# First product of a long kernel: weights on a second queue, products by factor, x turned one half ahead

## What was changed

ScalarE's own queue now loads the gains and the first 512 columns of half 0; SyncE's queue loads the other 512 of half 0, and `out_stored` counts the added transfer. In halves 0 to 3 (`FIRST_STEPS`), ScalarE and VectorE split the weights in two pieces of 512, and TensorE orders its matmuls by factor, with the next part of x turned between the two feature chunks of the half (`first_product`). In halves 4 to 7 the product has its old order, and the part of x for half s + 1 is turned behind product s. On ScalarE and VectorE part f of x now stands ahead of the split of half f. The matmuls ahead of the first turn go from 6 to 4, with one more behind it.

```diff
--- before.py
+++ after.py
@@ -112,7 +112,8 @@
 
 M_PW, M_WA, M_WX, M_COLS = 0, 4 * 512, 4 * 512 + 4 * P, 4 * 512 + 8 * P
 PREP = 32
-FIRST_WARM = 6
+FIRST_WARM = 4
+FIRST_STEPS = 4
 
 
 def releases():
@@ -419,10 +420,11 @@
 
             x_part(0)
             sp.dma_start(cst[:, C_ID:C_ID + P], consts1[:, C_ID:C_ID + P]).then_inc(set_loaded, 16)
-            sp.dma_start(kept[:, :, :], kept1).then_inc(set_loaded, 16)
-            for slot in range(RING):
+            sp.dma_start(raw[:, 0, 512:HALF], weights[0][:, 512:HALF]).then_inc(raw_loaded[0], 16)
+            for slot in range(1, RING):
+                x_part(slot)
                 sp.dma_start(raw[:, slot, :], weights[slot]).then_inc(raw_loaded[slot], 16)
-                x_part(slot + 1)
+            x_part(RING)
             for f in range(RING + 1, 8):
                 x_part(f)
             with sp.Fori(1, n_halves // RING) as r:
@@ -436,7 +438,7 @@
                 sp.wait_ge(out_copied2 if g % 2 else out_copied, g // 2 + 1)
                 t, c = g % 2, slice(512 * (g // 2), 512 * (g // 2) + 512)
                 sp.dma_start(out[t * P:t * P + P, c], out_rows[:, t, c]).then_inc(out_stored, 16)
-            sp.wait_ge(out_stored, 8 * 16)
+            sp.wait_ge(out_stored, 9 * 16)
 
 
         @block.gpsimd
@@ -653,16 +655,26 @@
             def layer_start(l):
                 u = UNITS1 * l
                 if l == 0:
+                    act.dma_start(kept[:, :, :], kept1).then_inc(set_loaded, 16)
+                    act.dma_start(raw[:, 0, 0:512], weights[0][:, 0:512]).then_inc(out_stored, 16)
                     act.wait_ge(const_set, 2)
                     act.activation(small[:, 90:91], U[:, 0, 0:1], ACT.Copy)
+                    act.wait_ge(out_stored, 16)
+                    act.activation(w_hi[:, 0, 0:512], raw[:, 0, 0:512], ACT.Copy).then_inc(first_hi, 1)
                     act.wait_ge(set_loaded, 32)
+                    act.wait_ge(hT_turned, 1)
+                    act.activation(hT[0][:, 0, :], work[:, 0, 0:SEQ], ACT.Copy, scale=kept[:, 0, 0:1]).then_inc(first_hi, 1)
+                    act.activation(hT[0][:, 1, :], work[:, 0, SEQ:2 * SEQ], ACT.Copy, scale=kept[:, 0, 1:2]).then_inc(hT_hi, 1)
                     act.wait_ge(raw_loaded[0], 16)
-                    act.activation(w_hi[:, 0, 0:512], raw[:, 0, 0:512], ACT.Copy).then_inc(first_hi, 1)
-                    h_hi(l, 0)
                     act.activation(w_hi[:, 0, 512:HALF], raw[:, 0, 512:HALF], ACT.Copy).then_inc(hi_ready, 1)
                     for f in range(1, 8):
-                        split(u, f, f + 1)
                         h_hi(l, f)
+                        if f < FIRST_STEPS:
+                            act.wait_ge(raw_loaded[f], 16)
+                            act.activation(w_hi[:, f, 0:512], raw[:, f, 0:512], ACT.Copy).then_inc(first_hi, 1)
+                            act.activation(w_hi[:, f, 512:HALF], raw[:, f, 512:HALF], ACT.Copy).then_inc(hi_ready, 1)
+                        else:
+                            split(u, f, f + 1)
                 else:
                     split(u, 0, 6)
                     h_hi(l, 6)
@@ -1165,8 +1177,16 @@
                     dve.tensor_tensor(w_lo[:, 0, 512:HALF], raw[:, 0, 512:HALF], w_hi[:, 0, 512:HALF], ALU.subtract)\
                         .then_inc(split_ready, 1)
                     for f in range(1, 8):
-                        split(u, f, f + 1)
                         h_lo(l, f)
+                        if f < FIRST_STEPS:
+                            dve.wait_ge(first_hi, f + 2)
+                            dve.tensor_tensor(w_lo[:, f, 0:512], raw[:, f, 0:512], w_hi[:, f, 0:512], ALU.subtract)\
+                                .then_inc(first_lo, 1)
+                            dve.wait_ge(hi_ready, f + 1)
+                            dve.tensor_tensor(w_lo[:, f, 512:HALF], raw[:, f, 512:HALF], w_hi[:, f, 512:HALF], ALU.subtract)\
+                                .then_inc(split_ready, 1)
+                        else:
+                            split(u, f, f + 1)
                 else:
                     split(u, 3, 6)
                     h_lo(l, 6)
@@ -1832,13 +1852,38 @@
 
         @block.tensor
         def _(pe):
-            def product(u, stat, s, b, early=False):
+            def first_product(s):
 
                 for kk in range(2):
-                    if early and kk == 0:
-                        pe.wait_ge(first_lo, 1)
-                    elif early or kk == 0:
-                        pe.wait_ge(split_ready, HALVES * u + s + 1)
+                    kc = 2 * s + kk
+                    hi, lo = (w[:, s % RING, 512 * kk:512 * kk + 512] for w in (w_hi, w_lo))
+                    if kk:
+                        pe.wait_ge(hT_hi, s + 1)
+                        pe.wait_ge(hi_ready, s + 1)
+                    else:
+                        pe.wait_ge(first_hi, s + 2)
+                        if s:
+                            pe.wait_ge(hT_hi, s + 1)
+                    for t in range(NT):
+                        pe.matmul(acc[:, t, :], hT[0][:, kc, t * P:t * P + P], hi, start=(kc == 0), stop=False)
+                    if kk:
+                        pe.wait_ge(split_ready, s + 1)
+                    else:
+                        pe.wait_ge(first_lo, s + 1)
+                    for t in range(NT):
+                        pe.matmul(acc[:, t, :], hT[0][:, kc, t * P:t * P + P], lo, start=False, stop=False)
+                    pe.wait_ge(hT_lo, s + 1)
+                    for t in range(NT):
+                        ins = pe.matmul(acc[:, t, :], hT[1][:, kc, t * P:t * P + P], hi, start=False, stop=False)
+                    if kk == 0:
+                        turn_h(0, s + 1)
+
+                ins.then_inc(split_free[s % RING], 1)
+
+            def product(u, stat, s, b):
+
+                pe.wait_ge(split_ready, HALVES * u + s + 1)
+                for kk in range(2):
                     kc = 2 * s + kk
                     for t in range(NT):
                         token = slice(t * P, t * P + P)
@@ -1850,14 +1895,14 @@
 
                 ins.then_inc(acc_ready if s == HALVES - 1 else split_free[s % RING], 1)
 
-            def halves(u, stat, a, b, parts=None, early=False):
+            def halves(u, stat, a, b, parts=None):
 
                 for s in range(a, b):
                     if parts is not None:
 
                         sem_, before = parts
                         pe.wait_ge(sem_, before + s + 1)
-                    product(u + s // HALVES, stat, s % HALVES, s // HALVES, early)
+                    product(u + s // HALVES, stat, s % HALVES, s // HALVES)
 
             def turn_h(l, f):
 
@@ -1882,13 +1927,16 @@
                         pe.matmul(work[:, 3, 0:256], U[:, 0, 0:P], U[:, 1, :], start=True, stop=True)
                     pe.wait_ge(set_loaded, 32)
                     turn_h(l, 0)
-                    turn_h(l, 1)
+                    pe.matmul(work[:, 3, 0:256], U[:, 0, 0:P], U[:, 1, :], start=True, stop=True)
 
                 pe.wait_ge(qk_evac, m["n"])
                 for s in range(8):
-                    halves(u, hT, s, s + 1, (hT_lo, 8 * l), l == 0 and s == 0)
-                    if l == 0 and s < 6:
-                        turn_h(l, s + 2)
+                    if l == 0 and s < FIRST_STEPS:
+                        first_product(s)
+                    else:
+                        halves(u, hT, s, s + 1, (hT_lo, 8 * l))
+                        if l == 0 and s + 1 < 8:
+                            turn_h(l, s + 1)
                     if l and s == 1:
                         turn_h(l, 6)
                         turn_h(l, 7)
```

## What the kernel has to compute

```python
def reference(x, norm_gain, w_in, ...):
    x = first_block(x, norm_gain, w_in, ...)      # 2 layers of hybrid_layer
    return second_block(x, meta_tokens_2, ...)    # 2 layers of another kind

def rms_norm(x, gain):
    xf = x.astype(jnp.float32)
    y = xf * lax.rsqrt(jnp.mean(xf * xf, axis=-1, keepdims=True) + RMS_EPS)
    return (y * gain.astype(jnp.float32)).astype(x.dtype)

def hybrid_layer(x, layer_idx, norm_gain, w_in, ...):
    h = rms_norm(x, norm_gain)                    # x: 1 x 256 x 2048
    proj = jnp.einsum('bsd,de->bse', h, w_in)     # w_in: 2048 x 20480
    (da_q, da_k, da_v, da_z, sb_q, sb_k, sb_v, sb_z,
     gate_a, gate_b) = split_columns(proj)
    ...
    return x + jnp.einsum('bsd,de->bse', y, w_out)
```

## The kernel as it stood

| what | before |
|---|---|
| time, median of 3 runs (lowest to highest) | 3240.41 us (3240.16 to 3240.66) |
| profiled execution: its time, its span | 3240.36 us, 3238.6 us |
| TensorE matmul busy | 3216.9 us (99%) |
| TensorE's share of the chain that ended last | 97% |
| ScalarE, VectorE, GpSimd busy | 52%, 62%, 15% |
| TensorE busy in 0 to 10 us, in 10 to 20 us, in 20 to 30 us | 7.32, 10.00, 10.00 us |
| start of one turn of x to the start of the next | 14.96 to 18.15 us |
| 3210 to 3215 us: TensorE busy, granted clock | 4.49 us, 1.00 |
| 3215 to 3220 us: TensorE busy, granted clock | 0.42 us, 0.81 |
| 3220 to 3225 us: TensorE busy, granted clock | 1.97 us, 0.50 |

### Its profile

The page is one execution under the profiler, slowest core; times in us unless marked ns, Lnnn a source line. Parts: engine busy times, 40 slices in busy tenths (PEclk is TensorE's granted clock), DMA queues, the critical chain, the costliest instruction groups (busy, mean ns, idle before and its releaser), DMA issues.

```text
span 3238.6 us, 48317 instructions
## 1 busy us (share of the span) xinstructions
PE 3216.9 (99%) x17394; PEld 2786.3 (86%) x17394; DVE 2017.3 (62%) x2305; ACT 1677.7 (52%) x2350; POOL 501.8 (15%) x424
## 2 busy tenths in 40 slices
PE   9999999999999999999999999999999999999998
PEld 7888888888888888888888888888889999999997
DVE  6667655545544455666655555544559887788866
ACT  5445455555444445445555555444446566465654
POOL 4544500000000003544500000000001000100000
PEclk9999999999999999999999999999999999999998
DMA  7555555555555555555555555555564444544443
GB/s 245 172 171 182 175 169 175 175 168 172 191 191 193 192 198 181 172 173 182 174 176 168 175 171 168 193 190 196 191 208 156 156 144 150 176 164 152 148 156 112
DMA packets 157148, 566.90 MB, mean 175 GB/s; under 512 B 17536, under 2 KB 19728, under 8 KB 156752
## 3 DMA queue, kind: packets, MB, share of 16 engines
q1 hardware_dynamic: 155680, 558.00, 52.1%
q0 software_dynamic: 1344, 7.16, 0.6%
HBM read 562.99 MB, written 2.10 MB: 174 GB/s over the span
## 4 chain that ended last, share of the span: by engine, by line
PE 97%; DVE 1%; POOL 1%; ACT 1%; issue 0%; POOLq 0%; ACTq 0%; DVEq 0%
PE acc L1847 23%; PE acc L1849 23%; PE acc L1848 23%; PE acc L2180 6%; PE acc L2181 6%; PE acc L2182 6%; PE work L1910 1%; PE work L2243 1%; PE work L2151 0%; PE work L2154 0%; PE work L2155 0%; PE work L2210 0%; PE work L2271 0%; PE work L1967 0%; PE work L1918 0%; PE work L1921 0%
## 5 line engine op out<-in xcount | busy, mean ns | idle before, releaser
L1145 DVE TENSOR_TENSOR w_lo<-raw,w_hi 128x1024 fp32r<-128x1024 f32 x1055 | 1399.7, 1337 | 987.7 <-ACT w_hi L630 858.0
L630 ACT ACTIVATE w_hi<-raw 128x1024 fp32r<-128x1024 f32 x831 | 873.4, 1057 | 902.7 <-PE acc L1849 897.1
L1847 PE MATMUL acc<-w_hi,hT_hi 128*128 128x512 f32 x2560 | 1013.6, 396 | 1.2 <-DVE hT_lo L1151 1.2
L1849 PE MATMUL acc<-w_hi,hT_lo 128*128 128x512 f32 x2560 | 998.0, 390 | 0.0
L1848 PE MATMUL acc<-w_lo,hT_hi 128*128 128x512 f32 x2560 | 996.6, 389 | 0.0
L1849 PEld LDWEIGHTS acc<-w_hi,hT_lo 128*128 128x128 f32 x2560 | 480.5, 188 | 102.6
L1847 PEld LDWEIGHTS acc<-w_hi,hT_hi 128*128 128x128 f32 x2560 | 480.9, 188 | 96.2 <-issue 1.4
L1848 PEld LDWEIGHTS acc<-w_lo,hT_hi 128*128 128x128 f32 x2560 | 481.3, 188 | 95.5
L644 ACT ACTIVATE w_hi<-raw 128x1024 fp32r<-128x1024 f32 x224 | 236.0, 1055 | 268.2 <-PE acc L2182 259.7
L2180 PE MATMUL acc<-h_hi,w_hi 128*128 128x272 f32 (+1 forms) x1088 | 318.5, 293 | 0.0
L2181 PE MATMUL acc<-h_lo,w_hi 128*128 128x272 f32 (+1 forms) x1088 | 311.9, 287 | 0.0
(11 more groups left out here) (362 smaller groups left out, 3794.6 us busy)
## 6 DMA issues: line engine op xcount, KB each, us to landing
raw<-weights SPq DMA_DIRECT2D x1056, 512.0 KB, 3.4
mat<-mats POOLq DMA_DIRECT2D x2, 1536.0 KB, 8.5
X<-x_in SPq DMA_DIRECT2D x8, 256.0 KB, 7.4
out<-out_rows SPq DMA_DIRECT2D x8, 256.0 KB, 2.5
par<-params POOLq DMA_DIRECT2D x2, 640.0 KB, 6.0
cst<-consts POOLq DMA_DIRECT2D x1, 704.0 KB, 6.2
cst<-consts POOLq DMA_DIRECT2D x1, 552.0 KB, 5.0
ropeC<-rope POOLq DMA_DIRECT2D x2, 256.0 KB, 6.6
```

What stands on the lines that cost most here:

```text
L630: act.activation(w_hi[:, slot, :], raw[:, slot, :], ACT.Copy).then_inc(hi_ready, 1)
L1145: dve.tensor_tensor(w_lo[:, s % RING, :], raw[:, s % RING, :], w_hi[:, s % RING, :], ALU.subtract)\
L1847: pe.matmul(o, stat[0][:, kc, token], hi, start=(kc == 0), stop=False)
L1849: ins = pe.matmul(o, stat[1][:, kc, token], hi, start=False, stop=(kc == KC - 1))
```

## On the chip

Run time went up by 0.58%.

The changed kernel takes 3258.88 us (median of 6 runs, 3256.35 to 3262.92) where the kernel before takes 3240.47 (3240.16 to 3240.92): ratio 1.0058, 95% interval 1.0047 to 1.0068, so 18.4 us slower. The profiled execution took 3262.92 us, the longest of the six, over a span of 3261.1 us; that of before spanned 3238.6, so the trace has 22.5 us to explain.

A forecast was written before the change was run, and what follows sets the result against it. TensorE was taken to bound the kernel, on 97% of the chain. Losses of 10.2, 2.0 and 2.7 us less 2.8 gained made 12.1 us slower: 3253 us, 8 times in 10 between 3248 and 3261.

The forecast's parts named there:

- The direction: Whole kernel: slower by over 0.2%, chance 0.88; within 0.2%, 0.09; faster by over 0.2%, 0.03.
- the main cause: Halves 5 to 7: TensorE idles through turn, hT_hi, copy of w_hi and subtraction, 3.4 us lost in each, 10.2 in three.
- Halves 1 to 4: Late pieces of x and weights lose 0.9 us in each of halves 1 to 3, 2.7 together; half 4 loses 2.0.
- The start: Half 0: first matmul at about 6.1 us instead of 8.93, 2.8 us gained.
- The later wait: TensorE's later wait of 1.0 us takes up next to nothing, as ScalarE's squares and evacuation shift as much.
- a tail: Gaps of 3.4 us on TensorE could bring its clock down, up to some 8 us more, outside the sum.

## Looking back

### Why the prediction was right, and where it missed

The forecast was 3253 us, slower by 12, with 3248 to 3261 as range; the kernel took 3258.88, 18.4 us slower. The direction and the main cause were right; three terms of the sum were not.

**The main cause is in halves 5 to 7.** There part s + 1 of x is turned only behind product s, and the split of the weights stands behind that part on ScalarE and VectorE. So turn, hT_hi, w_hi and w_lo run one behind the other with TensorE idle. Forecast: 3.76 us per half, 10.2 us lost in three. The trace of the change has 3.82 from turn to product in each (4.26 once, with a slow turn), and 10.8 us lost (3.47, 3.47, 3.83; the last is more since no turn stood there before). With x turned two halves ahead again in these halves and nothing else changed, the time fell from 3258.88 to 3246.56. With halves 4 to 7 alone changed, the old kernel rose from 3240.8 to 3256.85. So these halves are the main cause: in the profiled run 10.8 us of waits, and 6.0 for the clock that fell to half in halves 4 to 6.

Why the order on ScalarE and VectorE counts: with the split put ahead of x again and the turns left late, the product stood 2.44 instead of 3.82 us behind its turn, and the kernel took 3251.46. The Trainium skill, "TensorE: Matmul & The Clock Gate", section "Architectural detail: the array is 16× 32×32, not 1× 128×128", calls ScalarE's and VectorE's queues strictly first in, first out; by that rule a split whose operands are long there still waits behind the copy of x, and the trace agrees: ScalarE began the split of half 5 at 32.02, behind hT_hi at 31.29.

**Halves 1 to 4.** The forecast had 0.9 us in each of halves 1 to 3, as the pieces of the split come late behind the part of x, and 2.0 of wait ahead of half 4. The trace has 0.85 in half 1 and 0.87 in half 2; half 3 and the wait ahead of half 4 lost 2.64 together, of which the wait is 1.8.

**The start was mis-sized.** The first product was to start at about 6.1 instead of 8.93, 2.8 us gained. It started at 7.76, and by half 1 the kernel was 0.17 us late. The forecast had the first copy of the weights and part 0 of x ready near 5; the copy began only at 5.73, and the turn of part 0 at 5.92, when the identity matrix had landed. Then matmuls of half 0 ran 0.43 us apart where those of before ran 0.23 apart, which the sum did not have. That slow pace belongs to this run: in the profiled runs of three other kernels with the same start, the first product began at 7.16 to 7.49, its matmuls went at the pace of before, and half 1 began at 10.96 to 11.29 instead of 12.27. There 0.8 to 1.1 us were gained on the 12.10 of before, still not 2.8.

**The later wait was put at next to nothing.** ScalarE's and GpSimd's work on queries and keys was to shift as much as TensorE. It shifted more: TensorE's wait there grew from 1.0 to 2.2 us. GpSimd took 22.9 us from the evacuation of the queries and keys to their end, 21.9 before, and the evacuation itself came 3.8 us behind half 8's start instead of 3.6. Why GpSimd took longer is not shown.

**The clock was named only as a tail, up to 8 us, and it was the usual case.** In the profiled run it fell to 0.50 in halves 4, 5 and 6, and their products took 4.4 to 5.3 us instead of 2.84: 6.0 us. 0.50 is the lower of TensorE's two levels, 1.2 of 2.4 GHz. It was no accident of that run: the mean granted clock of a whole run was 0.995 or 0.996 in all six runs of the changed kernel, and 0.997 in all 15 runs of before taken beside the experiments. With zeros multiplied in the waits of the kernel that has only halves 4 to 7 changed, the clock stayed at 1.00 there, and the time fell from 3256.85 to 3252.77. In the changed kernel the same took 6.0 us off halves 4 to 7 in the profiled runs, what the slow products had cost; 1.6 were lost again where the clock fell behind the later wait, and the median fell by 1.8 only, from 3258.88 to 3257.11. The Trainium skill, same page, section "HAM oscillation — how this bites in real kernels", tells of a loop that waits for data between short bursts of matmuls and starts each burst at the throttled clock; the traces here agree in part: three products in a row ran wholly or mostly at 0.50, and the fourth, behind another wait of 3.2 us, ran at 1.00.

Added up for the profiled run: 0.2 by half 1, 2.5 in halves 1 to 3, 1.8 in half 4's wait, 10.8 in the waits of halves 5 to 7, 6.0 of clock, 0.1 to half 8, and 1.2 in the later wait, 22.6 in all against 22.5 in the spans. The forecast had -2.8, 2.7, 2.0, 10.2, none and none for them.

What stays open: how much of the median's 18.4 us is the clock. The changed kernel's times spread over 6.6 us, those of before over 0.8, and the profile is of the longest run, with a slow start that three other profiled runs do not have. The two partial kernels, 16.0 us for halves 4 to 7 alone and 5.8 with only their turns put back, add up to 21.8, more than the 18.4 of both.

### What to carry to other kernels

Count how many products ahead of its use an operand is made, and follow every engine's program order behind that step: with one product of lead time the chain of 3.8 us was hidden, with none it was paid in full, three times. Where an in-order engine makes two operands for the same product, let it make first the one whose inputs are there already (1.4 us per half here). Gaps on TensorE of 1.8 to 3.6 us mostly cost twice here: once as waiting, and again in the clock of the product behind them (10.8 us of waits and 6.0 of clock in the profiled run).

### What was not expected of the hardware

The clock fell not early in a wait but near its end or in the product behind it: in the changed kernel it was still 1.00 from 41 to 44 us, with TensorE idle, and 0.51 from 44 to 46, with TensorE busy. It fell behind waits as short as 1.8 us, three times in a row with the weights split ahead of x, and not behind one of 3.2, ahead of product 7 of the changed kernel. The same wait of 2.2 us for queries and keys was followed by a fall in the kernels with zeros multiplied in their waits (scores 8.0 us behind the turn) and by none in the changed kernel or with x turned two halves ahead (6.4). And the first matmuls of the changed kernel's profiled run stood 0.43 us apart in windows whose recorded clock is 1.00, which is the pace of the stretches recorded at 0.50; there the pace shows a slow engine, and the record does not.
